# One fused kernel: eight of twelve w_in loads dense, four inside the first attention, queries' decay added to the mask

### What is the reference?

```python
def fox_attention(q, k, v, f_logit, f_bias):
    ...
    log_f = jax.nn.log_sigmoid(f_logit.astype(jnp.float32) + f_bias.astype(jnp.float32))
    cum = jnp.cumsum(log_f, axis=1).transpose(0, 2, 1)
    ...
        s = jnp.einsum('bqhd,bkhd->bhqk', qb, k).astype(jnp.float32) * scale
        s = s + cq[..., None] - cum[:, :, None, :]
        p = jax.nn.softmax(jnp.where(pos[None, :] <= tq[:, None], s, MASK_VALUE), axis=-1)
        return jnp.einsum('bhqk,bkhd->bqhd', p.astype(v.dtype), v)
```

### What was edited?

- The dense stage takes 8 w_in loads instead of 10. Loads 10, 11, 3 and 6 are hosted in the attention steps; 3 and 6 are by feature, 256 columns a product. Steps host 12 products (the first 32), then 9, 8 and a last one 24, instead of 12, 6, 7 and 8.
- Only the first 8 modulation groups come in 2 MB halves. The next 12 come in pieces: 56 pieces in the dense stage (27 slots), 40 in the attention steps; three buffers in turn for each range of pieces.
- The tables are fetched in parts between pieces.
- For fox heads the decay of the queries is added to the causal mask by VectorE (`fox_table`, one step ahead), and the product that broadcast it into the scores is gone; the keys' decay is still a product.
- The order of the groups of pairs is another, two rounds of transposes of `o` move to a step of their own behind the attention, and sums of modulation groups take other banks and places.

```diff
-N_ADA, N_EARLY, N_FIRST_ADA, N_MID = 24, 17, 8, 3
+N_ADA, N_EARLY, N_MID = 24, 8, 12
...
-GROUP_SEQ = ([(qt, g) for qt in range(TT) for g in (1, 0)] + [(0, g) for g in (2, 3, 4, 5, 6)]
-             + [(1, g) for g in (2, 5, 6, 3, 4)])
+GROUP_SEQ = [(0, 1), (0, 0), (1, 1), (1, 0), (0, 4), (0, 2), (0, 3), (1, 2), (1, 3), (0, 5), (0, 6), (1, 5), (1, 6), (1, 4)]
+NSA_FIRST = (4, 2)
...
-W_IN_ORDER = (7, 8, 0, 1, 2, 3, 4, 5, 6, 9, 10, 11)
-N_DENSE = 10
+W_IN_ORDER = (7, 8, 0, 1, 4, 5, 2, 9, 10, 11, 3, 6)
+N_DENSE = 8
...
-HOSTED_UNITS = [(i, q, 4) for i in range(2) for q in range(4)] + [(2 + nb, q, 2) for nb in range(4) for q in range(2)]
+HOSTED_LOADS = W_IN_ORDER[N_DENSE:]
+HOSTED_UNITS = [(i, q, 4) for i in range(4) for q in range(4)] + [(4 + nb, q, 2) for nb in range(4) for q in range(2)]
 LAST_HOSTED = HOSTED + len(HOSTED_UNITS)
-N_STEPS = N_ATT + 3
-STEP_MM = [12] * 8 + [6] * 16 + [7] * 24 + [8] * 3
+N_STEPS = N_ATT + 4
+STEP_MM = [12] * 32 + [9] * 16 + [8] * 3 + [24]
...
-ADA_COUNT = [(k + 1) * 9 // 2 - k * 9 // 2 for k in range(32)]
...
-MID_PIECE = {(2 * i if i < 12 else 26 + (i - 12) * 18 // 11): i for i in range(8 * N_MID)}
+SLOT_PIECE = [range(k * 56 // 27, (k + 1) * 56 // 27) for k in range(27)] + [range(0)]
+MID_AT = ([*range(0, 8)] + [*range(9, 17)] + [*range(18, 26)] + [*range(33, 41)] + [*range(42, 50)])
+MID_PIECE = {n: 56 + k for k, n in enumerate(MID_AT)}
+ADA_END = [next(k for k in range(28) if 8 * m + 7 in SLOT_PIECE[k]) for m in range(7)]
+ADA_SUM_SLOT = {min(k + 2, 27): N_EARLY + m for m, k in enumerate(ADA_END)}
+ADA_READ_SLOT = {min(k + 4, 27): N_EARLY + m for m, k in enumerate(ADA_END[:-1])}
 MID_SUM = {n + 2: N_EARLY + i // 8 for n, i in MID_PIECE.items() if i % 8 == 7}
-FD_ROUNDS, DIFF_ROUNDS = (20, 21, 22, 23), (48, 49)
+FD_ROUNDS = (26, 27, 28, 29)
...
-            if i < 12:
-                return xn[:, 0, 1024:2048].rearrange("p (k n) -> p k n", n=CH)
-            at = xT_flat[:, 3072:4096] if i < 8 * N_MID else xn_flat[:, 2048:3072]
+            if i < 72:
+                at = arena[:, 12288 + i % 3 * 1024:12288 + (i % 3 + 1) * 1024]
+            elif i < 80:
+                at = arena[:, (0, 1024, 4096)[i % 3]:(1024, 2048, 5120)[i % 3]]
+            elif i < 8 * N_MID:
+                at = (xT_flat[:, 3072:4096], Wb[:, 1, 3 * UNIT:3 * UNIT + 1024], Wb[:, 1, 3 * UNIT + 1024:4 * UNIT])[i % 3]
+            else:
+                at = xn_flat[:, 2048:3072]
...
-            def early_loads(first, last):
-                with pool.Fori(first, last) as n:
-                    for half in range(2):
-                        pool.wait_ge(s_["early_used"], n * 2 + (half - 1))
-                        early_half(n, half).then_inc(s_[f"early_in{half}"], 16)
-
+                        .then_inc(s_[f"ada_in{which + half}"], 16)
+
+            def piece(i):
+                src = A["loads"][PLAN["ada_b"][0] + i // 8][:, (i % 8) * 2 * CH:(i % 8 + 1) * 2 * CH]
+                pool.dma_start(ada_piece(i), src.rearrange("p (k n) -> p k n", n=CH)).then_inc(s_[f"ada_in{i % 3}"], 16)
+
+            n_tabs = A["tabs"].shape[1]
+            a = N_ALIBI * TAB_W
+            cuts = [a + i * TAB_W * 2 for i in range(5)] + [n_tabs]
+            pool.wait_ge(s_["early_used"], 2 * N_EARLY)
+            for i in range(3):
+                piece(i)
             pool.wait_ge(s_["acc_free"], FIRST_ACC["mem"] + 4 + 2)
             pool.dma_start(mem_dram, arena[:, 8192:8192 + TT * D]).then_inc(s_["mem_saved"], 16)
-
             pool.wait_ge(s_["tr_ready"], 16)
-            for half in range(2):
-                nc.gpsimd.dma_start(cmp_w1[half * DH:half * DH + DH], A["cmp_w1"]).then_inc(s_["w1_in"], 16)
-            early_loads(N_FIRST_ADA + 1, N_EARLY)
-
-            n_tabs = A["tabs"].shape[1]
-            pool.wait_ge(s_["early_used"], 2 * N_EARLY)
-            for half, (a, b) in enumerate(((N_ALIBI * TAB_W, n_tabs), (0, N_ALIBI * TAB_W))):
-                nc.gpsimd.dma_start(arena[:, 12288 + a:12288 + b], A["tabs"][:, a:b]).then_inc(s_[f"tabs_in{half}"], 16)
-            for i in range(N_PIECES):
-                if i:
+            for i in range(3, N_PIECES):
+                if i in (3, 5):
+                    half = (i - 3) // 2
+                    nc.gpsimd.dma_start(cmp_w1[half * DH:half * DH + DH], A["cmp_w1"]).then_inc(s_["w1_in"], 16)
+                if i >= 20 and i % 6 == 2 and i <= 44:
+                    c0, c1 = cuts[(i - 20) // 6], cuts[(i - 20) // 6 + 1]
+                    nc.gpsimd.dma_start(arena[:, 12288 + c0:12288 + c1], A["tabs"][:, c0:c1]).then_inc(s_["tabs_in0"], 16)
+                if i == 74:
+                    pool.wait_ge(s_["piece_used"], 72)
+                    nc.gpsimd.dma_start(arena[:, 12288:12288 + a], A["tabs"][:, 0:a]).then_inc(s_["tabs_in1"], 16)
+                if i == 72:
+                    pool.wait_ge(s_["scored"], 16)
+                if i == 80:
+                    pool.wait_ge(s_["unit_done"], HOSTED + 4 * len(HOSTED_LOADS))
+                elif i >= 8 * N_MID:
                     pool.wait_ge(s_["piece_used"], i)
                 else:
-                    pool.wait_ge(s_["cmp_hidden"], 1)
-                if i == 12:
-                    pool.wait_ge(s_["unit_done"], unit_of(PLAN["w_in"][0] + 11, 3) + 1)
+                    pool.wait_ge(s_["piece_used"], i - 2)
                 if i == 8 * N_MID:
                     pool.wait_ge(s_["tr_ready"], R_FFN)
-                src = A["loads"][PLAN["ada_b"][0] + i // 8][:, (i % 8) * 2 * CH:(i % 8 + 1) * 2 * CH]
-                pool.dma_start(ada_piece(i), src.rearrange("p (k n) -> p k n", n=CH)).then_inc(s_["piece_in"], 16)
+                piece(i)
...
-                        for a in range(2):
-                            copy(crow[:, a], psum[0:FOX, TRB, 0:SEQ], scale=1.0 - 2 * a).then_inc(s_["crow_ready"], 1)
+                        copy(crow, psum[0:FOX, TRB, 0:SEQ], scale=-1.0).then_inc(s_["crow_ready"], 1)
+                        copy(ccol[:], psum[:, TRB, SEQ:SEQ + TT * FOX].rearrange("p (m i) -> p m i", m=TT))\
+                            .then_inc(s_["crow_ready"], 1)
...
-                if i < 2:
-                    w = W_IN_USED if i else CH
-                    copy(tm[:, m, (2 + i) * CH:(2 + i) * CH + w], src[:, 0:w]).then_inc(s_["hosted_free"], 1)
+                load = HOSTED_LOADS[i] if i < len(HOSTED_LOADS) else None
+                if load is None:
+                    act.wait_ge(s_["piece_used"], 80)
+                    copy(fd_part[i - len(HOSTED_LOADS)][:, m], src).then_inc(s_["hosted_free"], 1)
+                elif load >= 8:
+                    w = W_IN_USED if load == 11 else CH
+                    copy(tm[:, m, (load - 8) * CH:(load - 8) * CH + w], src[:, 0:w]).then_inc(s_["hosted_free"], 1)
                 else:
-                    copy(fd_part[i - 2][:, m], src).then_inc(s_["hosted_free"], 1)
+                    copy(qk[:, 4 * load + 2 * m:4 * load + 2 * m + 2], src.rearrange("p (c s) -> p c s", s=SEQ),
+                         scale=DH ** -0.5 if load < 4 else 1.0).then_inc(s_["hosted_free"], 1)
...
-                        nc.tensor.matmul(row[:, P:SEQ], logf[:, 1], tri, start=False, stop=True).then_inc(s_["crow_sum"], 1)
+                        nc.tensor.matmul(row[:, P:SEQ], logf[:, 1], tri, start=False, stop=True)
+                        col = psum[:, TRB, SEQ:SEQ + TT * FOX].rearrange("p (m i) -> p m i", m=TT)
+                        nc.tensor.matmul(col[:, 0], tri, logf[:, 0], start=True, stop=True)
+                        nc.tensor.matmul(col[:, 1], ones, logf[:, 0], start=True, stop=False)
+                        nc.tensor.matmul(col[:, 1], tri, logf[:, 1], start=False, stop=True).then_inc(s_["crow_sum"], 1)
...
-                        nc.tensor.matmul(bank, crow[:, 0, qs], ident[0:FOX, f:f + 1].broadcast_to([FOX, nk]),
-                                         start=False, stop=False)
-                        ins = nc.tensor.matmul(bank, ident[0:FOX, f:f + 1].broadcast_to([FOX, P]), crow[:, 1, 0:nk],
+                        ins = nc.tensor.matmul(bank, ident[0:FOX, f:f + 1].broadcast_to([FOX, P]), crow[:, 0:nk],
...
-                        ins = mm(psum[:, FILL_BANKS[j % 3], 0:width], x[:, 4 * q + k, m * P:(m + 1) * P], w[:, k, 0:width],
-                                 start=(q == 0 and u in (0, 12)), stop=(q == of - 1 and u in (11, 23)), skip_group_check=True)
+                        bank = psum[:, FILL_BANKS[j % 3]]
+                        first, last = q == 0 and u in (0, 12), q == of - 1 and u in (11, 23)
+                        if load is not None and load < 8:
+                            for c in range(2):
+                                cs = slice((2 * m + c) * P, (2 * m + c + 1) * P)
+                                ins = mm(bank[:, c * SEQ:(c + 1) * SEQ], w[:, k, cs], x[:, 4 * q + k],
+                                         start=(first and c == 0), stop=last, skip_group_check=True)
+                        else:
```

(121 more changed lines are left out.)

35 lines of the change are left out of this document (12 added, 23 removed).

### What does the profiler show before the change?

One profiled execution on the slowest core, in us unless ns is written; L12 is line 12 of the kernel. 1 busy time (PEld: TensorE's weight loads), 2 busy tenths in 40 slices (PEclk: granted clock), 3 DMA queues, 4 the chain that ended last, 5 costly groups with the idle time before them and its releaser, 6 DMA issues.

```text
span 2599.9 us, 35147 instructions
## 1 busy us (share of the span) xinstructions
PE 2520.6 (97%) x15126; PEld 2030.0 (78%) x15126; DVE 1568.6 (60%) x1843; ACT 1025.7 (39%) x1246; POOL 88.1 (3%) x162
## 2 busy tenths in 40 slices
PE   6999999889899999999999899999999999999999
PEld 3479997767688888888888788887888777777887
DVE  6778884666755555555444665546954454446864
ACT  2033334445443333333333444543654333333332
POOL 0000000000000000000000000001000000000000
PEclk9999999789899999999999999999999999999999
DMA  9988995333366666655555654456655333335654
GB/s 409 427 303 315 349 359 208 123 129 132 135 225 223 229 222 226 226 213 208 179 193 194 251 184 147 177 206 213 226 185 188 125 125 121 127 131 219 253 184 162
DMA packets 77802, 549.44 MB, mean 211 GB/s; under 512 B 8807, under 2 KB 8967, under 8 KB 22737
## 3 DMA queue, kind: packets, MB, share of 16 engines
q1 hardware_dynamic: 56656, 405.36, 43.2%
q0 software_dynamic: 20992, 141.85, 14.4%
HBM read 531.46 MB, written 12.58 MB: 209 GB/s over the span
## 4 chain that ended last, share of the span: by engine, by line
PE 90%; DVE 5%; DMA 3%; ACT 1%; issue 1%; SPq 0%; DVEq 0%; ACTq 0%
PE psum L2138 40%; PE psum L1015 25%; PE psum L2153 7%; PE psum L2211 4%; PE psum L2371 2%; PE psum L2121 2%; DMA weights<-in_loads 1%; DMA xT<-in_loads 1%; PE psum L1143 1%; PE psum L1152 1%; PE psum L1150 1%; PE psum L2193 1%; PE psum L2290 1%; PE psum L2312 1%; DVE arena L2577 1%
## 5 line engine op out<-in xcount | busy, mean ns | idle before, releaser
L1828 ACT ACTIVATE unit_high<-weights 128x1024 fp32r<-128x1024 f32 (+1 forms) x501 | 717.6, 1448 | 1098.7 <-PE psum L2138 612.9
L2533 DVE TENSOR_TENSOR unit_low<-weights,unit_high 128x2048 fp32r<-128x2048 f32 x229 | 524.6, 2291 | 441.3 <-ACT unit_high L1828 440.9
L1388 DVE TENSOR_TENSOR unit_low<-weights,unit_high 128x1024 fp32r<-128x1024 f32 x240 | 289.2, 1221 | 188.8 <-ACT unit_high L1828 188.7
L2138 PE MATMUL psum<-unit_high,z_high 128*128 128x512 f32 x1152 | 290.7, 395 | 1.8 <-DVE arena L2870 1.8
L2138 PE MATMUL psum<-unit_high,z_low 128*128 128x512 f32 x1152 | 284.7, 389 | 0.0
L2138 PE MATMUL psum<-unit_low,z_high 128*128 128x512 f32 x1152 | 284.6, 389 | 0.0
L1015 PE MATMUL psum<-unit_high,z_high 128*128 128x512 f32 x960 | 284.6, 406 | 0.0
L1015 PE MATMUL psum<-unit_high,z_low 128*128 128x512 f32 x960 | 266.9, 394 | 0.0
L1015 PE MATMUL psum<-unit_low,z_high 128*128 128x512 f32 x960 | 263.8, 396 | 1.3 <-DVE unit_low L1388 1.3
L2138 PEld LDWEIGHTS psum<-unit_high,z_high 128*128 128x128 f32 x1152 | 215.8, 190 | 46.4 <-DVE arena L2870 2.2
L2138 PEld LDWEIGHTS psum<-unit_high,z_low 128*128 128x128 f32 x1152 | 216.2, 188 | 45.3
(11 more groups left out here) (405 smaller groups left out, 2817.0 us busy)
## 6 DMA issues: line engine op xcount, KB each, us to landing
weights<-in_loads SPq DMA_DIRECT2D x380, 1024.0 KB, 4.8
arena<-in_ada_early POOLq DMA_DIRECT2D x26, 2048.0 KB, 11.3
xn<-in_loads POOLq DMA_DIRECT2D x44, 512.0 KB, 5.3
weights<-in_ada_early POOLq DMA_DIRECT2D x8, 2048.0 KB, 21.3
xT<-in_loads POOLq DMA_DIRECT2D x12, 512.0 KB, 3.9
gates_kept<-h POOLq DMA_DIRECT2D x12, 512.0 KB, 3.5
arena<-gates_kept POOLq DMA_DIRECT2D x12, 512.0 KB, 8.5
arena<-in_b_rows POOLq DMA_DIRECT2D x10, 512.0 KB, 6.9
```

What stands on the lines that cost most here:

```text
L1388: ins = V.tensor_tensor(ring_lo[:, g % RING, c], ring[:, g % RING, c], unit_hi[:, g % 2, c].bitcast(F32), ALU.subtract)
L1828: return nc.scalar.activation(out_, in_, ACT.Copy, scale=scale)
L2138: ins = mm(psum[:, bank + m, 0:width], xk[:, m * P:(m + 1) * P], w[:, k, 0:width], start=(first and i % 8 in (0, 4) and part == 0), stop=( ...
L2533: V.tensor_tensor(ring_lo[:, g % RING], ring[:, g % RING], unit_hi[:, g % 2].bitcast(F32), ALU.subtract)\
```

### What were the times without the change?

| | |
|---|---|
| time, median of 3 | 2599.95 us |
| profiled execution: its own time, span of its trace | 2601.68 us, 2599.9 us |
| PE, PEld, DVE, ACT, POOL busy | 97%, 78%, 60%, 39%, 3% |
| mean granted TensorE clock | 0.981 |
| DMA | 549.44 MB, mean 211 GB/s |

### What happened to the run time?

Change in run time: -0.45%.

The changed kernel takes 2582.89 us, the median of 9 runs (2577.35 to 2589.86), the kernel before on the same chips 2593.97 us (9 runs, 2588.40 to 2601.08). The ratio is 0.9955, interval 0.9942 to 0.9968: 11.7 us faster (8 to 15), a little over a third of the 32 us forecast. In a later set of runs on one chip it was 2581.43 us (10 runs) against 2596.66 us (20 runs), ratio 0.9940 (0.9922 to 0.9958).

A forecast was written before the change was run, and what follows sets the result against it. TensorE was taken to set the pace in the dense stage, and nothing to be full in the attention. Terms: -46 + 3 + 11 = -32 us, 2568 us, 8 times in 10 between 2545 and 2595.

The forecast's parts named there:

- the 32 us forecast: Whole kernel: -46 dense, +3 pieces' transfers and +11 attention sum to -32 us, giving 2568 us.
- The dense stage: Dense w_in stage, paced by TensorE: eight units of 5.8 us leave, 46 us off; pieces' transfers may cost 3 us.
- Hosted products: Attention: eight hosted units, 24 products each at 0.24 us, add 46 us of TensorE.
- Landing waits: Attention: VectorE's waits for pieces, 18.2% of 221.5 us, 40 us, are taken away by three buffers in turn.
- Decay: Attention: half of the decay products are taken away, about 8 us.
- The clock: Attention: perhaps 5 us off by a clock that was granted at 0.76 in the sparse middle.
- New waits between the engines: Attention: VectorE, about 183 us busy of 221, feeds TensorE in every step; 18 us charged for new waits.
- The attention's forecast of +11 us: Attention in sum: 46 - 40 - 8 - 5 + 18 = +11 us.

The follow-up runs named there:

- the last eight pieces made light: Changed kernel with VectorE's operations on attention's last eight modulation pieces cut from 512 columns to 8, transfers kept: 2568.31 us (0.9892); with the end reordered too, 2569.98 us.

### Why the prediction got the direction and missed the size

**The cause of the measured outcome.** Moving eight weight units (two loads of w_in) out of the dense stage into the attention steps is what makes the kernel faster; with these units put back into the dense stage and the rest of the change kept, it took 2615.35 us instead of 2581.43, 34 us more. The rest of the change is a net loss of about 19 us against the kernel before (ratio 1.007, 1.005 to 1.009): its steps are 11.5 us shorter, but the attention ends in a stretch that grew from 10 to 31 us, and the stages around it are 7 us longer. What is left is 12 us (ratio 0.9955), or 15 in the later runs.

**The dense stage (forecast: 46 us off, 3 us lost to the pieces' transfers).** Right: 254.4 us became 211.9, so 42.5 us less. The forecast had 5.8 us a unit, though 251.7 us over 40 units is 6.3; putting the eight units back cost 46.5 us, so 5.8 was the price. The pieces' landings lead the chain of waits there (32.5%), but TensorE stood still for less than 5 us. The stage varies: in one of the further traces it took 5 us more, 4.9 us of it one wait of TensorE for a low part.

**Hosted products (forecast: 24 products a unit at 0.24 us, 46 us more TensorE in the attention).** Wrong as a price. With and without these 192 products of 512 columns (they run as 384 of 256) the steps took 202.0 and 189.6 us: 12 us. The forecast took their length at the full clock and left out that the steps without them run at a low one. With four products a step the clock was granted at 0.60 in one stretch of 50 us, against 1.00 with twelve; for 30 us of that stretch it stood at 0.50, the lower of its two levels (1.2 and 2.4 GHz), and the same eight products of the attention took 1.81 us instead of 1.00. Over the whole attention with its end the granted clock was 0.82 in 223.1 us without the 192 products and 0.98 in 236.2 us with them. Time times clock gives 183 and 231 us, an estimate of what these stretches would be worth at the full clock: 48 us more, about the products' length, of which the higher clock paid three quarters. No run changed the clock alone, so this split is argued from the traces and not shown.

The busy time of TensorE did not give this away. The Trainium skill, "Perfetto Trace Analysis", section "Identifying the Most-Contended Engine", says that matmul busy time is a poor measure and the share of weight loads a better one. The traces agree in part: in the sparse middle of the kernel before matmuls were busy for 57.1 of 62.5 us and weight loads for 46.8, in a full stretch of the changed one for 72.0 and 66.6 of 72.0. But in the two stretches of 50 us, four products a step against twelve, both read nearly alike (48.3 and 47.5 us, 39.3 and 41.1), and only the clock (0.60 and 1.00) told them apart.

**Landing waits (forecast: 18% of the chain, 40 us, taken away by three buffers).** This is the step that failed most. The three buffers did take them away: in the steps of the changed kernel VectorE waits for no piece. But they were worth little. The kernel before with 22 of its 24 pieces not fetched gained 14 us (ratio 0.9943, 0.9921 to 0.9966), 12 us of it in the steps, although 40 us of transfers left the chain. A share of the chain says what the end hung on, not what it would save: next to each landing ran products and maxima nearly as long, which then took over.

**Decay (forecast: 8 us).** Right: with the queries' decay put back to a product, the steps took 9.4 us more and the kernel 5 to 7.

**The clock (forecast: 5 us).** The direction was right, the size was not, by an estimate of the same kind: over the steps the clock went from 0.90 (second trace of before) to 1.00 at nearly the same length (201.1 and 202.0 us), which is worth some 20 us at the full clock. The trace that the forecast started from had a low clock in the attention: it took 2601.7 us, a second trace of the same kernel 2595.1, and the whole difference lies in the steps (208.1 and 201.1 us).

**New waits between the engines (forecast: 18 us, in every step).** The amount came out near by luck: neither the place nor the mechanism was right. In the steps TensorE stood still for 3.9 us of 202.0, 3.7 of it for VectorE, against 14.7 us for VectorE in the second trace of before, although VectorE's work in the attention grew as forecast (182 us). 20 us came at the end of the attention. 24 products that used to lie in the steps and two rounds of transposes that used to lie between products stand alone there. TensorE works on them for some 10 us and idles for 11, first for VectorE, which is behind by the modulation pieces (their products with `c`, added up there), then for a modulation read that stands behind low parts in VectorE's queue. With the last eight pieces made light the end was 23 us and the kernel 13 to 15 us faster. Reordering the end alone only moved the gaps, 29 us.

**Not foreseen: 4 us in w_out.** Behind the idle stretch its products start at a granted clock of 0.76, before it was 1.00: the first 24 took 7.3 us instead of 5.7. A later run of 96 took 23.7 instead of 22.1.

The attention's forecast of +11 us was thus a sum of two errors that nearly cancelled, 40 for 12 us taken away and 46 for 12 us added, and of an end that wasn't drawn at all. Measured against the second trace of before: steps +1, end +21, w_out +4. So of the 15 us between the forecast -32 and the -17 of these traces, 11 lie in the attention and 4 in w_out.

In the steps, 12 us of landings and 9 of decay taken away and 12 of products added leave 10 us that something took back. The cause stays open. The three sizes come from different kernels and need not add: in the kernel with the eight units put back, which has neither these landings nor the queries' decay product, the steps were 11.5 us shorter than before, not 21. The 16 further pieces on VectorE are a candidate, but with little for it: TensorE waited 3.7 us for VectorE in all the steps, and the last eight pieces made light shortened them by 0.6 us. Of the end's growth, the part that is not backlog (some 11 to 13 us) is the serial work itself and the chain of high parts and evictions; no run took these away.

### What carries over to other kernels?

Before a share of transfers in the chain of waits is counted as gain, ask what runs beside each of them; leaving the transfers out in one run prices them, here at a third of their share. Products moved into a loop of dependent steps can cost far less than their length where the granted clock of that loop is low, here 12 us for 46. And draw the end of a pipeline by itself: work moved behind its last step is exposed in full, with every queue's backlog in front of it.

### What did the runs show of the hardware?

- The granted clock fell in stretches in which TensorE shows no idle time: 0.77 over four steps of the attention with 29.10 of 29.10 us busy, where the queries' decay was a product (fp32, 7 rows), and 1.00 over the same four steps without those products. In the kernel with the eight units put back it stood at 0.50 from 470 to 500 us with TensorE busy throughout.
- The kernel before varied together with its clock, and the changed one repeats: steps of 208.1 and 201.1 us in two traces of the one, 202.0 and 202.0 in two of the other. Over 20 runs of the kernel before, the fastest (2585.25 us) had a mean granted clock of 0.985 and the slowest (2607.41 us) 0.978.
- Right behind an idle stretch of 5.6 us and a round of transposes, four products of 512 columns took 2.06 us at the end of the changed kernel's attention, and 1.07 us four us later.
